# Constant products on TensorE in front of waits, and earlier key transposes in sample attention

### Which function is being tuned?

```python
def _layer(x, pos, past, s5_h0, gla_s0, conv_buf, lw):
    h = _rmsnorm(x, lw['norm_mix_g'])
    p = h @ lw['w_in']                                   # project
    u_s5, cq, ckv_raw, kpe_raw, gq, gk, gv, glow, gr = jnp.split(p, cuts, axis=-1)
    o_s5, s5_h = _s5_mixer(u_s5, s5_h0, ...)             # s5
    o_mla, ckv, kpe = _mla_mixer(cq, ckv_raw, kpe_raw, pos, past, ...)   # mla_prompt, mla_sample
    o_gla, gla_s = _gla_mixer(gq, gk, gv, glow, gr, gla_s0, ...)         # gla
    mix = jnp.concatenate([o_s5, o_mla, o_gla], axis=-1) @ lw['w_out']   # project_out
    x = x + mix
    f, new_buf = _conv_glu(x, conv_buf, ...)             # ffn
    return x + f, ckv, kpe, s5_out, gla_s, new_buf
```

### Which lines change?

A helper `keep_busy` multiplies two constants (the 128x128 identity and 512 columns of the mask of chunk starts) into a PSUM bank that nobody reads; the products' values are not used. Calls of it, with 1 to 10 products each, are put into TensorE's program: at the start of project, project_out and ffn, ahead of several waits in gla and mla_prompt, into each of gla's rounds, into twelve units of the last pair in mla_prompt, and ahead of the last waits of mla_sample. In gla's `second` the wait for the bank goes first, since the keepers write the bank that the output will use. Apart from that, mla_sample's first two `flip`s move ahead of the waits between the products with the own keys.

```diff
+    def keep_busy(self, pe, bank, n):
+        for _ in range(n):
+            pe.matmul(self.ps[:, bank, :], self.C("ident", P), self.C("chunk_reset")[:, 0:512], start=True, stop=True)
...
 # project
             def _(pe):
+                self.keep_busy(pe, 7, 10)
                 for m, (dst, parts) in enumerate(tiles):
                     pe.wait_ge(a_wl, m + 1)
...
 # gla
                 pe.wait_ge(c_min, 1)
+                self.keep_busy(pe, 0, 4)
                 pe.wait_ge(c_tre, 1)
                 for bank in (2, 3):
                     pe.matmul(ps[:, bank, :], S[0][:, 0:P], C("chunk_reset")[:, 0:512], start=True, stop=True)
+                self.keep_busy(pe, 0, 6)
                 pe.wait_ge(c_pre, 4)
                 pe.wait_ge(c_tre, 3)
...
+                self.keep_busy(pe, 0, 2)
                 pe.wait_ge(c_pre, 5)
                 pe.wait_ge(c_tre, 7)
...
                 def second(n):
+                    if n >= 2:
+                        pe.wait_ge(c_oc, n - 1)
+                    self.keep_busy(pe, 4 + n % 2, 2)
                     pe.wait_ge(c_attm, n + 1)
                     pe.wait_ge(c_st, 2 * n + 2)
-                    if n >= 2:
-                        pe.wait_ge(c_oc, n - 1)
...
 # mla_prompt
+                self.keep_busy(pe, 7, 4)
                 pe.wait_ge(d_sq, 1)
...
+                self.keep_busy(pe, 7, 3)
                 pe.wait_ge(d_var, 2)
...
+                self.keep_busy(pe, 7, 3)
                 pe.wait_ge(d_n, 1)
...
+                self.keep_busy(pe, 0, 4)
                 pe.wait_ge(d_tre, 5)
...
                 drained(pe, 2)
+                self.keep_busy(pe, 0, 3)
                 drained(pe, 6)
                 scores(0)
...
+                    if 2 <= v < 14 and p + 1 == PAIRS:
+                        if v == 2:
+                            drained(pe, out_of[p - 1, 1])
+                        self.keep_busy(pe, 7, 1)
                     if v == 14:
                         outputs(p, 0)
...
 # mla_sample
                     if kind == "prob":
+                        if x == GR - 1:
+                            self.keep_busy(pe, RING[r % len(RING)][0], 4)
                         pe.wait_ge(f_p, x + 1)
...
                 pe.matmul(x, W(1088, 64)[0:ROPE], self.kpe_s, start=False, stop=True).then_inc(f_self, 1)
+                for r in range(2):
+                    flip(*turns[r])
                 pe.wait_ge(f_sd, 1)
...
                 pe.wait_ge(f_sd, 3)
-                for r in range(5):
+                for r in range(2, 5):
                     flip(*turns[r])
...
+                self.keep_busy(pe, S_BANK, 2)
                 pe.wait_ge(f_end, 2)
...
+                self.keep_busy(pe, S_BANK, 2)
                 pe.wait_ge(f_end, 3)
...
 # project_out
+                self.keep_busy(pe, 7, 10)
                 for m in range(KT):
                     pe.wait_ge(o_wl, m + 1)
...
 # ffn
+                self.keep_busy(pe, 7, 6)
                 pe.wait_ge(g_in, 16)
```

### Where does the old version spend its time?

How to read it: one execution, slowest core, us unless ns; L and a number is a source line. 1 busy time by engine, 2 the same in 40 slices (tenths; PEclk the granted TensorE clock), 3 DMA queues, 4 the chain that set the end, 5 groups by cost and what they waited for, 6 DMA issues and landing times. The chain is left out here.

```text
span 3549.4 us, 50986 instructions
## 1 busy us (share of the span) xinstructions
PE 3219.9 (91%) x20834; PEld 2831.7 (80%) x20834; DVE 1812.9 (51%) x3100; ACT 908.2 (26%) x1461; POOL 243.9 (7%) x280
## 2 busy tenths in 40 slices
PE   5976899799889999999979588997989899999998
PEld 5964466556889999999979455765659899999998
DVE  4853565544344554554555545564442555455455
ACT  3023333344231111111220224333441311111113
POOL 2000000243000000000020000003410000000000
PEclk9995787899999999999989758898989999999999
DMA  4111100365111111111031201014631211111111
GB/s 95 49 36 24 38 5 10 113 191 166 48 47 45 54 53 35 53 53 36 21 48 33 54 10 34 5 36 149 204 107 32 68 50 46 35 53 53 36 42 65
DMA packets 226513, 207.04 MB, mean 58 GB/s; under 512 B 50245, under 2 KB 195781, under 8 KB 226133
## 3 DMA queue, kind: packets, MB, share of 16 engines
q1 hardware_dynamic: 200728, 119.38, 12.5%
q0 software_dynamic: 25600, 85.11, 7.7%
HBM read 193.58 MB, written 11.05 MB: 58 GB/s over the span
## 5 line engine op out<-in xcount | busy, mean ns | idle before, releaser
L189 PE MATMUL ps<-streamH,upH 128*128 128x344 f32 x2112 | 450.3, 322 | 3.1 <-DVE upL L2282 3.1
L189 PE MATMUL ps<-streamH,upL 128*128 128x344 f32 x2112 | 448.9, 321 | 0.0
L189 PE MATMUL ps<-streamL,upH 128*128 128x344 f32 x2112 | 447.2, 320 | 0.0
L189 PEld LDWEIGHTS ps<-streamH,upH 128*128 128x128 f32 x2112 | 356.2, 188 | 3.7 <-DVE upL L2282 3.3
L189 PEld LDWEIGHTS ps<-streamH,upL 128*128 128x128 f32 x2112 | 357.5, 189 | 0.0
L189 PEld LDWEIGHTS ps<-streamL,upH 128*128 128x128 f32 x2112 | 354.1, 188 | 0.0
L2220 ACT ACTIVATE upH<-hc 128x1024 fp32r<-128x1024 f32 x88 | 93.4, 1062 | 975.2 <-PE ps L189 973.1
L2342 DVE TENSOR_TENSOR xT<-xT,ps 128x1032 f32<-128x1032 f32 x176 | 216.0, 1228 | 227.5 <-PE ps L189 227.5
L415 PE MATMUL ps<-inH,inW 128*128 128x344 f32 (+1 forms) x1248 | 237.0, 326 | 41.8 <-DVE inW L467 41.8
L2303 DVE TENSOR_TENSOR hc<-ps,rstd 128x1032 f32<-128x1032 f32 x44 | 54.2, 1233 | 371.5 <-PE ps L189 371.5
L415 PEld LDWEIGHTS ps<-inH,inW 128*128 128x128 f32 (+1 forms) x1248 | 201.5, 186 | 49.4 <-DVE inW L467 43.2
(11 more groups left out here) (461 smaller groups left out, 5080.0 us busy)
## 6 DMA issues: line engine op xcount, KB each, us to landing
hc<-in_w_ffn_in SPq DMA_DIRECT2D x88, 512.0 KB, 3.8
hc<-in_w_ffn_out SPq DMA_DIRECT2D x44, 512.0 KB, 3.7
big<-in_w_in SPq DMA_DIRECT2D x22, 512.0 KB, 4.0
stream_raw<-in_w_out SPq DMA_DIRECT2D x16, 512.0 KB, 4.1
big<-in_x_prompt SPq DMA_DIRECT2D x1, 4096.0 KB
out_y_prompt<-big SPq DMA_DIRECT2D x8, 512.0 KB
scratch_y<-hc SPq DMA_DIRECT2D x16, 136.0 KB
scratch_u<-wring SPq DMA_DIRECT2D x4, 516.0 KB
```

Source lines behind the costliest of these rows:

```text
L189: last = pe.matmul(self.ps[:, bank + n, 0:NCOL], w, x[:, n * NCOL:(n + 1) * NCOL], start=(k == 0 and i == 0), stop=(k == len(terms) - 1 an ...
```

### How long did it take before?

| of the profiled execution | |
|---|---|
| its own time, and its span in the trace | 3551.02 us, 3549.4 us |
| mean granted TensorE clock | 0.921 |
| PE (TensorE products) busy | 3219.9 us, 91% of the span |
| DVE busy | 1812.9 us, 51% |
| ACT busy | 908.2 us, 26% |
| DMA | 207.04 MB, mean 58 GB/s |

### Did it help?

New time over old: 1.0049, so close to no change.

The changed kernel took 3554.56 us (median of nine runs, 3547.91 to 3562.22) against 3537.95 us for the kernel before on the same chip: a ratio of 1.0049, 95% interval 1.0039 to 1.0059. It is slower by some 17 us, where 40 us less was forecast.

The account below looks back on a forecast made before the run. TensorE was taken to bound the kernel nearly everywhere, with gains only where its clock is below full. Net 17 + 9 + 3 - 9 = 20 us a layer, 40 us for two: about 3495 us, range 3450 to 3545.

Parts of the forecast that it names:

- The loop of the linear attention gains 17 us a layer.: Gated linear attention: added products lift the clock from 0.50; eight rounds save about 14 us, the loop's tail about 3.
- a round was to take 5.9 us in place of 7.67: Linear attention's loop: 3.9 us at full clock plus 2.0 us for two added products, if they lift the clock.
- the loop's tail: End of the linear attention's loop: about 3 us saved, part of the 17 us a layer.
- Ten products fit into project's longest wait, and stages that start warm save 3 us each, 9 us a layer.: Heads of project, project_out and ffn: products fit a 16.4 us wait in project; about 3 us saved for each stage.
- The sample attention's earlier transposes hide 3.5 us a layer.: Sample attention: transposes moved earlier hide up to 3.5 us a layer, entered in the sum as 3.
- The last pair's twelve keepers cost about 5 us a layer.: Prompt attention's last pair: twelve products cost 11.8 us, TensorE idled only about 0.8 us in 5; about 5 us more.
- The keepers in the head of prompt attention overrun their waits.: Prompt attention's head, with those before the linear attention's loop: longer than their short waits, some 4 us a layer lost.
- The strongest way to the other side: the loop's clock stays at 0.50.: Linear attention's loop: two products a round at half clock, 63 us lost in all, about 3570 us; slower 0.20.
- the 18 us of costs: Both layers' overrunning keepers (some 4 us a layer) and last pair's twelve (about 5), the 9 subtracted in the layer sum.

### Why was the prediction wrong?

It forecast 3495 us, some 40 us less; measured were 3554.56 us, ratio 1.0049. The forecast gain did not come because the loop of the linear attention, which was to give most of it, gave nothing: it takes 56.9 us a layer without the added products (the keepers) and 57.1 to 64.9 us with them, since the keepers in it take 20 to 26 us, as much as the risen clock saves or more. The main cause of the slowdown is two costs. Twelve keepers in the last pair of the prompt attention lengthen a stretch that already ran at full clock: 11 us in two layers (1.0028 with them and 0.9997 without, with nothing else changed but small filling products in a long wait). And the added instructions moved the feed-forward loop to a place from which TensorE fetches its code again in every pass: 7.4 us (1.0049, and 1.0028 with the loop's place alone put right). Together these are 18 us; all the rest of the change is worth nothing that can be measured (0.9997, interval 0.9985 to 1.0008), and there the prediction had seen some 50 us.

- *"The loop of the linear attention gains 17 us a layer."* This is the term that failed most. That the keepers lift the clock there was right: the stage's mean is 0.54 to 0.57 without them, 0.77 to 0.87 with them. Its size was not: a round was to take 5.9 us in place of 7.67. At full clock it took 6.34 us: 1.98 us of keepers, and 4.36 us of the round's own work where half of 7.67 had been taken. And not every round was at full clock: after a wait of 1.73 us for DVE, 0.19 us in the kernel before, the clock was at half again, the round's two keepers took 3.6 us, and that round took 11.1 us. In the changed kernel's profile the loop took 57.2 us in the first layer and 60.4 in the second, against 56.9 in both, and 20.7 us of the 57.2 are keepers. Only the loop's tail came as forecast, 2.3 us less in place of 3. Without these 28 keepers, and the rest of the changed kernel with the loop's place put right, the kernel took 8 us more (1.0050 and 1.0028, intervals that overlap), not 34; whether the 8 us are theirs is not shown. The estimate took half the time for a round at full clock, and the best round for all eight.
- *"Ten products fit into project's longest wait, and stages that start warm save 3 us each, 9 us a layer."* The products do not fit. Of the longest wait, 16.4 us in the second layer, 12.0 us lie in project itself, and in the first layer 8.6 of 15.2 us; in project_out the first product had come 6.5 and 6.7 us after the stage's start. Ten keepers took 9 to 12 us, and TensorE went from the last of them into its own first product. That product came 1.4 to 3.2 us later, and the full clock gave back 1.6 to 2.4 us. Project took 173.6 and 175.1 us against 171.6 and 174.8, and project_out 105.8 and 104.4 against 104.6 and 105.2. Only the feed-forward's head gained, 1.5 and 1.4 us by the same product in both traces.
- *"The sample attention's earlier transposes hide 3.5 us a layer."* The wait vanished from the list of waits, and the stage took 228.6 and 229.6 us against 228.7 and 231.0: 0.1 and 1.4 us.
- *"The last pair's twelve keepers cost about 5 us a layer."* Right: 11 us in two layers by the times, 6.6 and 6.4 us a layer by the traces. It was read from a stretch whose clock was 1.00 before the change and after it.
- *"The keepers in the head of prompt attention overrun their waits."* Right in kind and in part given back: the first product came 4.1 us later than before, and by the stage's 200th product record 2.0 us of that were left, in either layer.
- *"The strongest way to the other side: the loop's clock stays at 0.50."* It did not stay there. The other side came by the two costs above. The figure for this way, 3570 us, was also added up wrongly: 63 us lost and 25 gained leave out the 18 us of costs, with which it is some 3590.
- Not in the sum at all: code that is not run more often, but lies elsewhere. The prediction counted what the added instructions take to run and not where they push the rest. In the kernel before, 27 small products in the set-up, and no keeper, made the same stalls in the feed-forward: it took 776.7 and 774.2 us against 770.8 and 770.1, with 182 packets of code against 128.

What stays open: why the prompt attention takes 281 us in one profiled execution and 287 us in another with the same code, or in one execution 284.3 us in the first layer and 289.4 in the second. The difference lies in a half-clock stretch of its first two pairs, with 4 to 6 us of time, and it is as large as a term of the sum, so a stage time from a single profile resolves no less than that.

### What carries over to other kernels?

Give TensorE work in front of a wait only where the clock in that stretch is low, and price the work against the stretch with the clock risen: what becomes the limit there, and does TensorE reach a new wait at which the clock falls again? Count a wait from the start of the stage in which the work stands, for the part ahead of it cannot be filled from there. Where the clock is already full, such work is only delay. And when instructions are added ahead of a long device loop, look at the instruction queue's packets and at the gap at each jump back; some tens of filling instructions in a wait that is long anyhow can put the loop back.

### What did the runs show of the hardware?

- A loop's place in the code decides whether TensorE keeps it. With 364 instructions added ahead of it, or 108, the feed-forward's loop was fetched in each pass (185 and 182 packets on the instruction queue). With 256 or 512 it was not (129 to 132 packets, against 128 with none). That fits a period of 256 instructions, and so the block that the Trainium skill gives in "Runtime: NRT & Kernel Launch" (Instruction fetch mechanics); a shorter one, such as 128, would fit these places as well. Each jump back then costs 0.9 to 1.4 us of an idle TensorE. The same section calls the cost of crossing a block's boundary "mostly hidden"; inside a pass the trace agrees (20.00 us busy in 20 at 1400 us).
- Busy throughout and full clock are not the same: in the loop of the linear attention TensorE was shown busy in 5 us of 5 at a granted clock of 0.50, and with two full 128x128 by 512 products in a round, and others ahead of the loop, the stage ran at 0.77 to 0.87 on the mean.
- Twelve products of 0.86 us, 10.3 us in all, cost 5.5 us a layer by the times and 6.4 to 6.6 us by the traces where TensorE idled 1 us in 10: the idle time took up less than half of them.
